# Reordering the expert stage of a two-layer diffusion trunk on one core: gate product ahead of the weight split, six weight slots, and slots released by VectorE

### Which function is being tuned?

```python
def moe_swiglu(h, router_w, router_b, w1, w3, w2):
    logits = h @ router_w + router_b
    top_logit, top_idx = lax.top_k(logits, TOP_K)
    gates = ...
    for e in range(N_EXPERTS):
        out = out + gates[..., e:e + 1] * ((silu(h @ w1[e]) * (h @ w3[e])) @ w2[e])
```

### Which lines change?

- `expert_tile` on ACT and DVE: in even steps from 2 on, `gate_in` and `gate_mul` now stand ahead of `weight_hi(j + 2)` and `weight_lo(j + 2)`. The odd steps keep their order.
- The experts' pairs go round six slots: the ring's four, and two in the work buffer that are free in this stage (columns 4096 and 10240). A pair may be loaded when pair j - 6 is split, no longer j - 4. The first tile's six loads go out without a wait for a split.
- Before the experts, a split pair's slot is released by `w_lo[1]`, which DVE raises with the split of the pair's second half. `pair_is_used` goes from `gemm_pair` and from the last pair of `projection`: 12 pairs of input and 4 of output projection in each layer and 22 up pairs, 54 in all. `released(n)` gives semaphore and count. SP's loads before the experts are written out in place of a loop.
- Three semaphores are merged into others, and two are new (`pair_in` 4 and 5): `hg_sg` into `hg_rt`, `mo_fr` and `mo_go` into `mo_step`.

```diff
+PLAIN = DEPTH * MOD_PAIRS + DOWN_PAIRS
+MRING, M_RING = 6, (4096, 10240)
...
+        def released(n):
+            split = direct = 0
+            for stage, l, count in STAGES:
+                plain = count if stage == "mod" else DOWN_PAIRS if (stage, l) == ("ffn", 0) else 0
+                j = n - FIRST[stage, l]
+                if j < count:
+                    if j < count - plain:
+                        return w_lo[1], split + j + 1
+                    return pair_used, direct + j - (count - plain) + 1
+                split += count - plain
+                direct += plain
...
+        def moe_in(j):
+            q = j % MRING
+            return (MOE0 + q) % RING if q < RING else q
+        def moe_slot(j):
+            q = moe_in(j)
+            return ring[:, q * PAIR:(q + 1) * PAIR] if q < RING else W[:, M_RING[q - RING]:M_RING[q - RING] + PAIR]
...
-            with sp.Fori(0, groups) as i:
-                for j in range(RING):
-                    sp.wait_ge(pair_used, i * RING + (j + 1))
-                    load(j, i * RING + (RING + j))
...
+            for n in range(RING, MOE0):
+                sp.wait_ge(*released(n - RING))
+                load(ring, n % RING, n)
...
                 for j in range(PER):
-                    if isinstance(s, int) and j < RING:
-                        sp.wait_ge(pair_used, MOE0 + j - RING + 1)
-                    else:
-                        sp.wait_ge(w_lo[0], s * PER + (split0[DEPTH] + j - RING + 1))
-                    load((MOE0 + j) % RING, e * PER + (MOE0 + j))
+                    if not isinstance(s, int) or j >= MRING:
+                        sp.wait_ge(w_lo[0], s * PER + (split0[DEPTH] + j - MRING + 1))
+                    elif j < RING:
+                        sp.wait_ge(*released(MOE0 + j - RING))
+                    sp.dma_start(moe_slot(j), stream[e * PER + (MOE0 + j)]).then_inc(pair_in[moe_in(j)], 16)
...
                             more, ready if u == 0 else None).then_inc(acc_done[u], 1)
-                pair_is_used()
...
                 last.then_inc(S("hv_mm"), 1)
-                pair_is_used()
...
                 for j in range(EXP_UP):
+                    if j >= 2 and j % 2 == 0:
+                        gate_in(s, (j - 2) // 2)
                     weight_hi(s, j + 2)
-                    if j >= 2:
-                        (gate_in if j % 2 == 0 else gate_hi)(s, (j - 2) // 2)
+                    if j >= 2 and j % 2:
+                        gate_hi(s, (j - 2) // 2)
...
                 for j in range(EXP_UP):
+                    if j >= 2 and j % 2 == 0:
+                        gate_mul(s, (j - 2) // 2)
                     weight_lo(s, j + 2)
-                    if j >= 2:
-                        (gate_mul if j % 2 == 0 else gate_lo)(s, (j - 2) // 2)
+                    if j >= 2 and j % 2:
+                        gate_lo(s, (j - 2) // 2)
```

More of the change, by code:

```diff
@@ L132 @@
     **{n: 2 * KD for n in ("n_h", "n_mod", "n_hi", "n_lo")},
-    "o_hi": KD, "o_lo": KD,
+    "o_hi": KD, "o_lo": KD, "hg_rt": 2,
     **{n: 2 for n in ("hg_sig", "hg_f", "hg_ln", "hg_b", "hg_ex", "hg_tr", "hg_kt", "hg_kh", "hg_u", "hg_fin", "hg_att")},
@@ L193, in at @@
             return l * EVENTS.get(name, 1) + n
-        pair_in = [S("pair_in", j) for j in range(RING)]
+        pair_in = [S("pair_in", j) for j in range(MRING)]
         pair_used = S("pair_used")
@@ L252, in V, with moe_loads @@
             return vec[:, l * NV + col:l * NV + col + n]
+        def released(n):
[15 more added lines that the diff above has]
+            return ring[:, q * PAIR:(q + 1) * PAIR] if q < RING else W[:, M_RING[q - RING]:M_RING[q - RING] + PAIR]
+        def moe_loads(j):
+            q = moe_in(j)
+            return (len(range(q, MOE0, RING)) if q < RING else 0) + j // MRING + 1
         def acc(u):
@@ L273, in _, with load @@
         def _(sp):
-            def load(j, n):
-                sp.dma_start(ring[:, j * PAIR:(j + 1) * PAIR], stream[n]).then_inc(pair_in[j], 16)
+            def load(buf, j, n):
+                sp.dma_start(buf[:, j * PAIR:(j + 1) * PAIR], stream[n]).then_inc(pair_in[j], 16)
             for n in range(RING):
-                load(n, n)
-            groups = (MOE0 - RING) // RING
-            with sp.Fori(0, groups) as i:
-                for j in range(RING):
-                    sp.wait_ge(pair_used, i * RING + (j + 1))
-                    load(j, i * RING + (RING + j))
-            for n in range(RING + groups * RING, MOE0):
-                sp.wait_ge(pair_used, n - RING + 1)
-                load(n % RING, n)
+                load(ring, n, n)
+            for n in range(RING, MOE0):
+                sp.wait_ge(*released(n - RING))
+                load(ring, n % RING, n)
             sp.wait_ge(S("rt_v"), 3)
@@ L336, in _ @@
                                     zero[:, None, :].to_broadcast([P, n, 4])).then_inc(S("mo_xs"), 16)
-            pool.sem_inc(S("mo_fr"), 1)
             for c in range(NT):
@@ L353, in until @@
                 pool.wait_ge(sem, value)
-                pool.sem_inc(S("mo_go"), 1)
+                pool.sem_inc(S("mo_step"), 1)
             def fetch(s):
@@ L1144, in hgrn @@
                 act(factor, factor, ACT.Sqrt).then_inc(S("hg_rt"), 1)
-                act(slot(PJ_G, 2), slot(PJ_G, 2), ACT.Silu).then_inc(S("hg_sg"), 1)
+                act(slot(PJ_G, 2), slot(PJ_G, 2), ACT.Silu).then_inc(S("hg_rt"), 1)
             def mla(l):
@@ L1251, in weight_hi @@
             def weight_hi(s, j):
-                r = (MOE0 + j) % RING
-                sc.wait_ge(pair_in[r], s * (16 * PER // RING) + 16 * ((MOE0 + j) // RING + 1))
+                sc.wait_ge(pair_in[moe_in(j)], s * (16 * PER // MRING) + 16 * moe_loads(j))
                 if not isinstance(s, int) or s or j >= 3:
-                    sc.wait_ge(pair_used, s * PER + (MOE0 + j - 2))
-                copy(moe_part(j, 0), ring[:, r * PAIR:(r + 1) * PAIR]).then_inc(w_hi[0], 1)
+                    sc.wait_ge(pair_used, s * PER + (PLAIN + j - 2))
+                copy(moe_part(j, 0), moe_slot(j)).then_inc(w_hi[0], 1)
             def token_hi(s):
@@ L1265, in gate_in @@
             def gate_in(s, gi):
-                sc.wait_ge(pair_used, s * PER + (MOE0 + 2 * gi + 2))
+                sc.wait_ge(pair_used, s * PER + (PLAIN + 2 * gi + 2))
                 src = ps[:, gi % 2, :].rearrange("p (h u c) -> p h u c", h=2, u=2)[:, :, 0]
@@ L1277, in result @@
             def result(s, hf):
-                sc.wait_ge(pair_used, s * PER + (MOE0 + EXP_UP + 2 * hf + 2))
-                sc.wait_ge(S("mo_fr"), s + 1)
+                sc.wait_ge(pair_used, s * PER + (PLAIN + EXP_UP + 2 * hf + 2))
+                sc.wait_ge(S("mo_step"), s * 5 + 1)
                 copy(W[:, M_Y + hf * 512:M_Y + (hf + 1) * 512], ps[:, 6 + hf, :]).then_inc(S("mo_y"), 1)
@@ L1633, in hgrn @@
                 head_rsqrt(H0, 1.0 / N, EPS, ALU.add, "hg_ms", "hg_rt", 1, l)
-                ve.wait_ge(S("hg_sg"), at("hg_sg", l, 1))
+                ve.wait_ge(S("hg_rt"), at("hg_rt", l, 2))
                 ve.drain()
@@ L1980, in weight_lo @@
             def weight_lo(s, j):
-                r = (MOE0 + j) % RING
                 ve.wait_ge(w_hi[0], s * PER + (split0[DEPTH] + j + 1))
-                tt(moe_part(j, 1), ring[:, r * PAIR:(r + 1) * PAIR], moe_part(j, 0).bitcast(F32), ALU.subtract
+                tt(moe_part(j, 1), moe_slot(j), moe_part(j, 0).bitcast(F32), ALU.subtract
                    ).then_inc(w_lo[0], 1)
```

### Where does the old version spend its time?

How to read it: one execution, slowest core, us unless ns; L and a number is a source line. 1 busy time by engine, 2 the same in 40 slices (tenths; PEclk the granted TensorE clock), 3 DMA queues, 4 the chain that set the end, 5 groups by cost and what they waited for, 6 DMA issues and landing times.

```text
span 4437.1 us, 51587 instructions
## 1 busy us (share of the span) xinstructions
PE 3434.8 (77%) x21518; PEld 2803.2 (63%) x21518; DVE 1841.3 (41%) x2581; ACT 1139.0 (26%) x1515; POOL 87.7 (2%) x108
## 2 busy tenths in 40 slices
PE   8796676578787879999795676657777868888885
PEld 3794433256566869977695433346576758878885
DVE  0226642443333342200426642353443456666664
ACT  1312122210100131100312122210100346666663
POOL 0000000000000000000000000000000010000001
PEclk9896776688786889999896686677687889999998
DMA  7220000011010102211120000000000077877874
GB/s 293 74 70 7 2 1 0 0 43 68 33 67 20 57 34 75 76 67 57 38 74 13 1 2 0 0 1 1 1 1 2 21 254 285 302 288 282 297 282 174
DMA packets 61114, 373.20 MB, mean 84 GB/s; under 512 B 7472, under 2 KB 13600, under 8 KB 19872
## 3 DMA queue, kind: packets, MB, share of 16 engines
q1 hardware_dynamic: 50848, 335.04, 21.3%
q0 software_dynamic: 8288, 25.79, 1.6%
q10 hardware_dynamic: 1824, 10.15, 0.6%
HBM read 356.05 MB, written 14.90 MB: 84 GB/s over the span
## 4 chain that ended last, share of the span: by engine, by line
PE 67%; DVE 16%; ACT 7%; issue 6%; DVEq 2%; DMA 2%; POOL 0%; ACTq 0%; SPq 0%; POOLq 0%
PE ps L414 11%; PE ps L418 6%; PE ps L958 5%; PE ps L904 4%; PE ps L437 4%; ACT moe_w_r L1038 3%; PE ps L648 3%; PE ps L665 2%; PE ps L761 2%; PE ps L774 2%; PE ps L962 2%; PE ps L568 2%; PE ps L773 2%; PE ps L677 2%; DVE moe_w_r L1984 1%
## 5 line engine op out<-in xcount | busy, mean ns | idle before, releaser
L414 PE MATMUL ps<-work_r,work_r 128*128 128x320 f32 x3328 | 520.7, 315 | 84.7 <-DVE work_r L1463 84.7
L1984 DVE TENSOR_TENSOR moe_w_r<-ring,moe_w_r 128x2048 fp32r<-128x2048 f32 x204 | 465.4, 2291 | 252.1 <-ACT moe_w_r L1038 250.9
L1038 ACT ACTIVATE work<-ps 128x512 f32<-128x512 f32 (+9 forms) x494 | 200.0, 437 | 1417.5 <-PE ps L791 328.5
L414 PEld LDWEIGHTS ps<-work_r,work_r 128*128 128x128 f32 x3328 | 502.0, 192 | 86.6 <-ACT work_r L1038 44.2
L1038 ACT ACTIVATE moe_w_r<-ring 128x2048 fp32r<-128x2048 f32 x204 | 388.4, 1911 | 222.5 <-PE ps L962 203.3
L958 PE MATMUL ps<-moe_w_r,moe_x_r 128*128 128x256 f32 x2176 | 315.7, 303 | 2.2 <-DVE moe_x_r L1991 2.2
L958 PEld LDWEIGHTS ps<-moe_w_r,moe_x_r 128*128 128x128 f32 x2176 | 297.3, 210 | 2.6 <-issue 2.6
L418 PE MATMUL ps<-work_r,work_r 128*128 128x320 f32 x1664 | 260.9, 309 | 0.0
L418 PEld LDWEIGHTS ps<-work_r,work_r 128*128 128x128 f32 x1664 | 248.3, 188 | 0.0
L568 PE MATMUL ps<-work 64*128 64x128 f32 x1280 | 154.4, 408 | 81.6 <-DVE work L1612 60.8
L437 PE MATMUL ps<-ring,cs 128*2 128x256 f32 x768 | 182.1, 386 | 21.8 <-DMA const<-const_d 16.8
(11 more groups left out here) (339 smaller groups left out, 5086.4 us busy)
## 6 DMA issues: line engine op xcount, KB each, us to landing
ring<-stream_d SPq DMA_DIRECT2D x317, 1024.0 KB, 5.1
moe_ys<-work POOLq DMA_DIRECT2D x34, 256.0 KB, 4.5
sw<-sw_d ACTq DMA_DIRECT2D x2, 2336.0 KB, 18.3
x<-x_in ACTq DMA_DIRECT2D x1, 2560.0 KB, 22.7
moe_hs<-work POOLq DMA_DIRECT2D x5, 512.0 KB, 3.2
y<-x SPq DMA_DIRECT2D x5, 512.0 KB, 3.5
const<-const_d ACTq DMA_DIRECT2D x1, 1860.0 KB, 14.6
work<-moe_who POOLq DMA_DIRECT2D x17, 2.0 KB, 5.5
```

The source lines that it names most:

```text
L414: mm(out, stat(hi, k), mov(x_, k, i), start=(k == 0 and x_ == 0), stop=False)
L1038: return act(dst, src, ACT.Copy)
L1984: tt(moe_part(j, 1), ring[:, r * PAIR:(r + 1) * PAIR], moe_part(j, 0).bitcast(F32), ALU.subtract).then_inc(w_lo[0], 1)
```

### How long did it take before?

| | us |
|---|---|
| median of 3 runs | 4453.14 (4444.33 to 4464.3) |
| the profiled execution | 4438.68 |
| span of its instructions | 4437.1 |
| PE busy in the span | 3434.8 |
| DVE busy | 1841.3 |
| ACT busy | 1139.0 |
| mean granted TensorE clock | 0.826 |

### Did it help?

Run time went down by 3.1%.

| | before | after |
|---|---|---|
| median | 4458.72 us (4 runs, 4444.33 to 4468.83) | 4316.83 us (4 runs, 4315.31 to 4328.82) |
| the profiled execution | 4438.68 | 4316.19 |
| span | 4437.1 | 4314.6 |
| PE busy | 3434.8 | 3403.4 |
| mean granted TensorE clock | 0.826 | 0.821 |

The changed kernel takes 0.969 of the time before, with a 95% interval of 0.9656 to 0.9724: 142 us less by the medians, 122.5 us less between the two profiled executions.

What follows compares the result with a forecast made beforehand. In the experts waits between engines, mainly PE's 101.0 us before `turn_g`, set the pace. Experts -112, start +4, products -10 gave -118: 4438.7 to 4320.7, and 14.5 us offset to the median made 4335 us, range 4312 to 4400.

Steps and rivals of the forecast that it cites:

- wait before `turn_g(1)`, `(2)`: Expert tile: PE's wait for `gate_mul` falls from 1.78 us to 0 at each, covered by a 2.88 us pair.
- before `turn_g(0)`: Expert tile: PE's wait before the first `turn_g` falls from 2.34 to 0.4 us.
- before `turn_g(3)`: Expert tile: a new PE wait of about 1.0 us appears, as DVE's gate work follows later splits.
- in the down pair: First down pair of an expert tile: PE's wait for `gate_lo` falls from 1.3 to 0.6 us.
- lower clock, per tile: Experts: most of the 2.2 us a tile lost at 1.2 GHz goes, since waits left are short; 0.5 stays.
- gather at `turn_in`: Expert tile: next tile's tokens land at 23.2 us, PE arrives at 24.8; slow gathers add 0.4 us on average.
- start: Start of the experts: six loads at once keep queues full longer beside POOL's scatters and first gather; +4 us.
- 54 products: Dense stages: tiny PE products left out save 0.18 us each, 10 us in all.
- The floor: Expert tile: PE's own work is twelve pairs, four `turn_g` of 0.44 and one `turn_in`: 37.4 us.
- the rival of the gather: Expert tiles: POOL's three steps each land 2 us later, tile 43.5 to 44.5 us, about 4404 us; chance 0.17.
- The six slots: Experts' weight loads: priced at 0 alone, but keep DMA off the path at 39.5 us a tile.
- Slower: Expert tiles: POOL's three transfers each take twice as long behind six loads, tile 55 us, about 4575; chance 0.04.

Runs made afterwards that it cites:

- v1: The changed kernel with POOL's gather issued two tiles ahead, before the stores of the current tile; 4302.51 us, ratio to before 0.9667.
- second profile: The changed kernel, not altered, profiled again, as was the kernel before; their experts took 654.5 and 792.2 us.
- e1: The kernel before with only the gate work moved ahead of the weight split, four slots kept; 4328.81 us, ratio to before 0.9746.
- e2: The changed kernel with the old order of gate work and weight split on ACT and DVE; 4441.83 us, ratio to before 0.9999.
- v3: The changed kernel with the gather two tiles ahead and gate group 3 before the splits of pairs 9 and 10; 4266.33 us, ratio 0.9573.
- v5: v3 with SP sending only two loads of the first expert tile until the first gather has landed; 4270.92 us, ratio to before 0.9589.
- e3: The changed kernel with four slots in the experts in place of six; 4333.05 us, ratio to before 0.9731.
- v2: The changed kernel with gate group 3 ahead of the splits of pairs 9 and 10 on ACT and DVE; 4299.31 us, ratio to before 0.9668.

### Why was the prediction right, and where its terms were off?

Predicted were 4335 us with a range of 4312 to 4400, measured 4316.8.

| step | predicted | measured |
|---|---|---|
| wait before `turn_g(1)`, `(2)` | 1.78 to 0 | 0 |
| before `turn_g(0)` | 2.34 to 0.4 | 0.3 (the low part ahead of it starts 1.26 us earlier, 0.96 at the others) |
| before `turn_g(3)` | new, 1.0 | hidden behind the gather; 1.03 in v1 |
| in the down pair | 1.3 to 0.6 | 0.1; 0.3 in v1 |
| lower clock, per tile | 2.2 to 0.5 | 0.3: 4 slow down pairs of 1.3 us in 15 tiles |
| granted clock, experts | 0.97 or more | 0.96 with the idle start of the stage, 0.99 from 3600 to 4200 (0.94 and 0.95 before) |
| gather at `turn_in` | 0.4 | 1.6 (23.8 / 15) |
| a tile | 40.4 | 39.2; 39.0 in the second profile |
| experts | -112 | -131 |
| start | +4 | +3.1; +1.6 between the second profiles |
| 54 products | -10 | -11.8 |
| mixing stages | 0 | +18.4, the clock |
| sum, profiled executions | -118 | -122.5 |

The mechanism was right: e1 and e2 show that the wait of the gate work behind the weight split was nearly all of it. The tile came close partly by luck, because its errors have both signs. Measured it is 37.0 of PE's own work (with the 0.3 at `turn_g(0)`), 1.6 at `turn_in`, 0.2 of smaller waits and 0.3 of the lower clock, 39.1 of the 39.2. Predicted were 1.2 us too little for the gather and 2.2 too much for the waits behind it, `turn_g(0)` and the floor. These steps were off.

**The clock.** "Ends: none of it goes, all of it goes. I keep 0.5." The size was near, 0.3, the reason was not. "All waits left are 1.0 or less" left out the one that the same prediction put at `turn_in`, and the slow rows are behind that one: four times in 16 tiles in the changed kernel, behind waits of 2.2 to 2.8 us. In its second trace they are three, behind 1.8, 1.9 and 2.0 us, while other waits of up to 2.0 had none behind them, so the length of the wait alone does not decide. By what the prediction cites of the Trainium skill (TensorE: Matmul & The Clock Gate, Part 1), that sustained activity releases the throttle, all 2.2 us would have gone. That is what v1, v3 and v5 show, where PE does not wait for the gather; the changed kernel does not.

**The floor.** I added 0.44 us per `turn_g`, its own row. The next pair starts 0.14 behind it, or 0.2 where PE has waited, so the floor is 37.0.

**The gather.** I took its landing time from the trace of before, 6.1 us. In the changed kernel it is

```profile
DMA to landing us min/median/max: 8.4/8.8/9.9
```

beside weight loads that now fill more of the time (DMA's share of the stage 0.87 in place of 0.77). The depth of the ring is not what did it: with four slots in the fast tile (e1) it is 9.4, and with six in the slow one (e2) 5.7. This is the rival of the gather, at half its size: 2.7 us later in one of POOL's three steps. The store and the row read stayed (the gather is issued 15.3 us behind the second store, 3886.06 - 3870.73 in the timeline of POOL; in the earlier trace rows 15.5). It cost little only because it replaced the waits before `turn_g(3)` and in the down pair, 1.6 us in the prediction, 1.4 in v1.

**The six slots.** Priced at 0 by themselves, "what keeps DMA off the path": measured at 11 to 22 us of the gain in the experts. The text said that the slots are needed at such a tile, and the sum used them without a price; what going without them costs was nowhere.

**The scale.** I added 14.5 us because the profiled execution of before lay that far under its median. The changed kernel's profiled execution lies 0.6 under its own. That offset is most of the 18 us by which 4335 is above 4316.8. That the profiled execution of before was a short one was no reason why that of the changed kernel should be; the spread sits mostly in stages that the change does not touch. Luck helps here too: the experts gained 19 us more than the sum had, and the stages outside them lost 18 for which it had nothing. The scale is mixed once: the 4575 of "Slower" counts from the profiled execution, the other rivals from the median; from there it is 4589.

### What carries over to other kernels?

When an engine does short work that another engine waits for behind long work that nobody waits for yet, put the short work first; but count how late that makes the long work, and read the waits again afterwards, since a shorter cycle turns slack into a wait (here the gather, then the last gate group, then the slots). A buffer's depth has no price of its own: it is worth nothing in a slow cycle and 2.4 us a tile in a fast one. Where whole runs spread by 1%, compare the stage in the traces, and use one stage that the change does not touch to see what the spread is. And ask what a count leaves out: that of rows of 16 matmuls missed the pair that a wait had split, the one place where the lower clock was left.

### What was not expected of the hardware?

- A gather of 512 KB by POOL landed in 6.1 us in the median in the kernel before (DMA at 289 GB/s from 3600 to 4200) and in 5.7 in e2 (288). In the faster kernels it was 8.8 in the changed one (345 GB/s), 8.6 in v1 (352), 9.4 in e1 (340), 10.0 in e3 (334), 10.4 in v2 (352) and 10.7 in v3 (364). It lands later where the loads fill more of the time, but among the faster kernels the rate does not order it, and what does is open.
- The granted clock of stages 1100 to 1200 us long differed between kernels with the same instructions in them (0.73 to 0.75 in the first), by up to 27 us of time, and repeated to 2 us in the first stage and 5 to 8 in the second for the two kernels that were traced twice.
- One wait of PE per tile was enough for a stretch at 1.2 GHz: behind a wait for the gather of 2.2 to 2.8 us, twelve matmuls took 2.7 to 2.9 us in place of 1.7. In the kernel before, with three waits of 1.8 to 2.9 us per tile, one or two pairs were partly at 1.2 GHz in most tiles.
